# A recurrence's preparation by tiles: counts and banks per product, three products on GpSimd, tables loaded in the projection before it

### Which function is being tuned?

```python
def rwkv_mix(zr, z_prev0, wkv0, lp):
    z_prev = jnp.concatenate([z_prev0[:, None, :].astype(zr.dtype), zr[:, :-1]], axis=1)
    xs = zr + (z_prev - zr) * lp['rwkv_mu']
    r, k, v, wl, al, gl = jnp.split(xs, RWKV_SPLITS, axis=-1)
    w = -jax.nn.softplus(-(lp['rwkv_w0'] + jnp.tanh(wl) @ lp['rwkv_w_up'])) - 0.5
    a = jax.nn.sigmoid(lp['rwkv_a0'] + al @ lp['rwkv_a_up'])
    g = jax.nn.sigmoid(gl) @ lp['rwkv_g_up']
    heads = lambda t: t.astype(f32).reshape(B, T, RWKV_HEADS, HEAD_DIM)
    kk = heads(k * lp['rwkv_k_k'])
    kk = kk / jnp.maximum(jnp.sqrt(jnp.sum(kk * kk, -1, keepdims=True)), 1e-12)
    k = k * (1.0 + (a - 1.0) * lp['rwkv_k_a'])
    r_h, k_h, v_h, a_h = heads(r), heads(k), heads(v), heads(a)
    decay = jnp.exp(-jnp.exp(heads(w)))
    ...
    bonus = jnp.sum(r_h * k_h * lp['rwkv_r_k'], -1, keepdims=True) * v_h
    o = (on + bonus.reshape(B, T, RWKV_WIDTH)) * g
```

### What does the change do?

All tables (up, keep, masks, ident2) are asked for in the projection stage, into tiles that live through the recurrence; three of the chunks' tiles take the place of up and keep once those have been used. In the preparation every product of two matmuls has a number and one of three pairs of banks in turn; it waits for the reader of the third product before it. The key sums come before g, the bonus sums before the spread. The squares of the keys and two of the last four products go from VectorE to GpSimd, and the three exponentials wait for the difference of the running sums instead of the bonus sums.

```diff
 def project_stage(...):
                 sp.dma_start(shift[1].rearrange("p c s -> p (c s)"), k.d["shift"]).then_inc(prev_in, 16)
+            for tile, source in early:
+                sp.dma_start(tile, source).then_inc(k.r.early_in, 16)
             for n in range(ring, ntiles):
...
 def rwkv_prepare_stage(k):
+        prods = k.sb(ctx, "prods", [P, 4, T])
+        W, A, SUM, G, BONUS, UNIT = 0, 4, 8, 9, 13, 17
+        pair = lambda i: 2 * (i % 3)
...
         def _(sp):
-            sp.dma_start(up.rearrange("p c s -> p (c s)"), k.d["up"]).then_inc(loaded, 16)
-            sp.dma_start(keep[:], k.d["keep"]).then_inc(loaded, 16)
+            sp.wait_ge(r.early_in, 16 * len(r.early))
...
         def _(dve):
-            nc.vector.tensor_tensor(tmp, kk[:], kk[:], ALU.mult).then_inc(v_at, 1)
-            dve.wait_ge(s_at, S.at("sw"))
             for n in range(4):
+                dve.wait_ge(act_took, W + n + 1)
                 last = nc.vector.tensor_tensor_scan(cum[:, n, :], keep[:], sw[:, n, :], 0.0, ALU.mult, ALU.add)
...
+            for n in range(4):
+                nc.vector.scalar_tensor_tensor(out=prods[:, n, :], in0=xs[:, n, :], scalar=k.par("r_k", n),
+                                               in1=r.ht[:, n, :], op0=ALU.mult, op1=ALU.mult).then_inc(prodded, 1)
+            dve.wait_ge(act_took, SUM + 1)
             ch.link(nc.vector.tensor_scalar(norms[:], norms[:], 1e-12, None, ALU.max))
+            nc.vector.reciprocal(norms[:], norms[:]).then_inc(inverted, 1)
             for n in range(4):
+                dve.wait_ge(made, BONUS + n + 1)
+                nc.vector.tensor_tensor(halves(r.bonus[:, n, :]), k.pair(pair(BONUS + n)), halves(xs[:, 8 + n, :]),
+                                        ALU.mult).then_inc(dve_took, 1)
...
             for n in range(4):
+                dve.wait_ge(made, UNIT + n + 1)
+                nc.vector.tensor_tensor(halves(kk[:, n, :]), k.pair(pair(UNIT + n)), halves(kk[:, n, :]),
+                                        ALU.mult).then_inc(dve_took, 1)
+            dve.wait_ge(dve_took, 8)
+            ch.link(nc.vector.tensor_tensor(r.bt[:], r.bt[:], kk[:], ALU.mult))
+            dve.wait_ge(raised, 3)
             nc.vector.tensor_copy(r.ends[:, :, 0:NCH], tmp[:, :, CH - 1:SEQ:CH])
             nc.vector.tensor_copy(r.ends[:, :, NCH:], tmp[:, :, SEQ + DEC_SEQ - 1:T:DEC_SEQ])
-            nc.vector.tensor_tensor(r.rt, r.rt, tmp, ALU.mult)
             nc.vector.tensor_tensor(kk[:], kk[:], sw, ALU.mult)
-            nc.vector.tensor_tensor(r.bt[:], r.bt[:], cum, ALU.mult)
-            nc.vector.tensor_tensor(r.ht, r.ht, cum, ALU.mult).then_inc(v_at, 1)
+            ch.link(nc.vector.tensor_tensor(r.bt[:], r.bt[:], cum, ALU.mult))
+        def _(pool):
+            pool.wait_ge(keyed, 1)
+            nc.gpsimd.tensor_tensor(tmp, kk[:], kk[:], ALU.mult).then_inc(squared, 1)
+            pool.wait_ge(prodded, 4)
+            pool.wait_ge(raised, 2)
+            nc.gpsimd.tensor_tensor(r.ht, r.ht, cum, ALU.mult).then_inc(mixed, 1)
+            nc.gpsimd.tensor_tensor(r.rt, r.rt, tmp, ALU.mult).then_inc(mixed, 1)
+            pool.wait_ge(mixed, 2)
...
         def _(act):
+            for first, dst, bias in ((W, sw, "w0"), (A, r.bt, "a0")):
                 for n in range(4):
+                    act.wait_ge(made, first + n + 1)
+                    nc.scalar.activation(halves(dst[:, n, :]), k.pair(pair(first + n)), ACT.Sigmoid,
+                                         bias=k.par(bias, n)).then_inc(act_took, 1)
+            act.wait_ge(made, SUM + 1)
+            nc.scalar.activation(halves(norms[:]), k.pair(pair(SUM)), ACT.Sqrt).then_inc(act_took, 1)
+            for n in range(4):
+                act.wait_ge(made, G + n + 1)
+                nc.scalar.activation(halves(r.g[:, n, :]), k.pair(pair(G + n)), ACT.Copy).then_inc(act_took, 1)
-            act.wait_ge(e_at, E.at("bonussum"))
+            act.wait_ge(differed, 1)
             nc.scalar.activation(tmp, cum, ACT.Exp, scale=-DECAY).then_inc(raised, 1)
+            act.wait_ge(raised, 1)
+            nc.scalar.activation(cum, cum, ACT.Exp, scale=DECAY).then_inc(raised, 1)
+            nc.scalar.activation(sw, sw, ACT.Exp, scale=-DECAY).then_inc(raised, 1)
...
         def _(pe):
+            def begin(i):
+                if i >= 3:
+                    before = i - 3
+                    if before < BONUS:
+                        pe.wait_ge(act_took, before + 1)
+                    else:
+                        pe.wait_ge(dve_took, before - BONUS + 1)
+            # in order: product(W + n), product(A + n), the key sums, product(G + n),
+            # product(BONUS + n) after prodded, product(UNIT + n) after inverted
...
 def rwkv_chunks_stage(k):
-            sp.dma_start(c.masks.rearrange("p m t -> p (m t)"), k.d["masks"]).then_inc(loaded, 16)
-            sp.dma_start(c.ident2, k.d["ident2"]).then_inc(loaded, 16)
...
-            pe.wait_ge(loaded, 32)
...
-            dve.wait_ge(loaded, 32)
```

More of the change, by code:

```diff
@@ L299, in rest, with project_stage @@
                                        ALU.subtract).then_inc(self.lowered, 1)
-def project_stage(k, weights, ntiles, gain, rhs, dst, gates=None, shift=None):
+def project_stage(k, weights, ntiles, gain, rhs, dst, gates=None, shift=None, early=()):
     nc = k.nc
@@ L467, in rwkv_prepare_stage @@
         xs = r.xs
+        up, keep = r.up, r.keep
         last9 = k.sb(ctx, "last9", [P, RCOLS, 9])
-        up = k.sb(ctx, "up", [P, 2, 512])
-        keep = k.sb(ctx, "keep", [P, T])
+        prods = k.sb(ctx, "prods", [P, 4, T])
         norms = k.sb(ctx, "norms", [P, T])
[L472 to L476, removed]
+        W, A, SUM, G, BONUS, UNIT = 0, 4, 8, 9, 13, 17
+        low, made, act_took, dve_took = k.sems(ctx, "low", "made", "act_took", "dve_took")
+        kept9, keyed, squared, differed, prodded, inverted, raised, mixed, stored, chain = k.sems(
+            ctx, "kept9", "keyed", "squared", "differed", "prodded", "inverted", "raised", "mixed", "stored", "chain")
         sw, cum, tmp = Z[:, 0:4, :], Z[:, 4:8, :], Z[:, 8:12, :]
         kk = r.kt
+        pair = lambda i: 2 * (i % 3)
         block = ctx.enter_context(nc.Block())
@@ L483, in _ @@
         def _(sp):
-            sp.dma_start(up.rearrange("p c s -> p (c s)"), k.d["up"]).then_inc(loaded, 16)
-            sp.dma_start(keep[:], k.d["keep"]).then_inc(loaded, 16)
-            sp.wait_ge(v_at, V.at("last"))
+            sp.wait_ge(r.early_in, 16 * len(r.early))
+            sp.wait_ge(kept9, 1)
             sp.dma_start(k.d["out_shift"], last9.rearrange("p c s -> p (c s)")).then_inc(stored, 16)
@@ L492, in _ @@
             ch = Chain(dve, chain)
-            nc.vector.tensor_copy(last9[:], Z[:, 0:RCOLS, SEQ - 1:T:DEC_SEQ]).then_inc(v_at, 1)
-            dve.wait_ge(loaded, 32)
-            dve.wait_ge(v_at, V.at("last"))
+            nc.vector.tensor_copy(last9[:], Z[:, 0:RCOLS, SEQ - 1:T:DEC_SEQ]).then_inc(kept9, 1)
             for n in range(4):
                 last = nc.vector.tensor_scalar(kk[:, n, :], xs[:, 4 + n, :], k.par("k_k", n), None, ALU.mult)
-            ch.link(last)
-            nc.vector.tensor_tensor(tmp, kk[:], kk[:], ALU.mult).then_inc(v_at, 1)
@@ L501, in _ @@
-            dve.wait_ge(s_at, S.at("sw"))
+            last.then_inc(keyed, 1)
+            dve.wait_ge(r.early_in, 16 * len(r.early))
+            dve.wait_ge(kept9, 1)
             for n in range(4):
+                dve.wait_ge(act_took, W + n + 1)
                 last = nc.vector.tensor_tensor_scan(cum[:, n, :], keep[:], sw[:, n, :], 0.0, ALU.mult, ALU.add)
             ch.link(last)
-            nc.vector.tensor_tensor(sw, cum, sw, ALU.subtract).then_inc(v_at, 1)
-            dve.wait_ge(s_at, S.at("aa"))
+            nc.vector.tensor_tensor(sw, cum, sw, ALU.subtract).then_inc(differed, 1)
@@ L508, in _ @@
             for n in range(4):
+                dve.wait_ge(act_took, A + n + 1)
                 last = nc.vector.tensor_scalar(r.bonus[:, n, :], r.bt[:, n, :], -1.0, k.par("k_a", n), ALU.add, ALU.mult)
             ch.link(last)
-            nc.vector.scalar_tensor_tensor(out=r.ht, in0=r.bonus[:], scalar=1.0, in1=xs[:, 4:8, :],
-                                           op0=ALU.add, op1=ALU.mult).then_inc(v_at, 1)
-            dve.wait_ge(s_at, S.at("rooted"))
+            ch.link(nc.vector.scalar_tensor_tensor(out=r.ht, in0=r.bonus[:], scalar=1.0, in1=xs[:, 4:8, :],
+                                                   op0=ALU.add, op1=ALU.mult))
@@ L515, in _ @@
+            for n in range(4):
+                nc.vector.scalar_tensor_tensor(out=prods[:, n, :], in0=xs[:, n, :], scalar=k.par("r_k", n),
+                                               in1=r.ht[:, n, :], op0=ALU.mult, op1=ALU.mult).then_inc(prodded, 1)
+            dve.wait_ge(act_took, SUM + 1)
             ch.link(nc.vector.tensor_scalar(norms[:], norms[:], 1e-12, None, ALU.max))
-            nc.vector.reciprocal(norms[:], norms[:]).then_inc(v_at, 1)
```

(84 more changed lines are left out.)

### Where does the old version spend its time?

The page is one execution under the profiler, slowest core; times in us unless marked ns, Lnnn a source line. Parts: engine busy times, 40 slices in busy tenths (PEclk is TensorE's granted clock), DMA queues, the critical chain, the costliest instruction groups (busy, mean ns, idle before and its releaser), DMA issues. The chain is left out here.

```text
span 2903.8 us, 51463 instructions
## 1 busy us (share of the span) xinstructions
PE 2569.2 (88%) x20574; PEld 2165.9 (75%) x20574; DVE 1443.5 (50%) x3149; ACT 1030.4 (35%) x1819; POOL 896.8 (31%) x782
## 2 busy tenths in 40 slices
PE   7984887898866998799999988799999999999969
PEld 6973885686545978799999877667777777677748
DVE  3354444314744224479999855344444444444443
ACT  2012111223622020134444466444444444444432
POOL 0000000000000000001111555577777777777710
PEclk9986997897976999899999999899999999999989
DMA  3210000522212220156656444899999999999932
GB/s 118 81 34 21 4 4 18 184 83 69 64 35 66 66 88 30 58 176 186 184 183 186 144 173 173 294 344 349 337 336 344 345 350 337 335 346 358 342 129 69
DMA packets 206886, 511.22 MB, mean 176 GB/s; under 512 B 31938, under 2 KB 99010, under 8 KB 205186
## 3 DMA queue, kind: packets, MB, share of 16 engines
q1 hardware_dynamic: 150338, 340.04, 34.8%
q0 software_dynamic: 56320, 167.98, 16.0%
HBM read 463.49 MB, written 48.56 MB: 176 GB/s over the span
## 5 line engine op out<-in xcount | busy, mean ns | idle before, releaser
L2335 POOL TENSOR_TENSOR wide<-wide,sif 128x2048 f32<-128x2048 f32 (+1 forms) x10 | 52.7, 5267 | 1580.8 <-DVE wide L2451 1580.8
L2585 POOL DMA_INDIRECT dots<-dots,place x320 | 373.7, 1168 | 125.8 <-issue 97.2
L2589 POOL DMA_INDIRECT v_row<-in_peer_v,expert x320 | 367.0, 1147 | 97.5 <-issue 97.5
L2720 DVE TENSOR_TENSOR v_lo<-v_raw,v_hi 128x1024 fp32r<-128x1024 f32 x128 | 157.1, 1227 | 367.9 <-ACT v_hi L2669 367.9
L2200 PE MATMUL ps<-h_hi,u_hi 128*128 128x320 f32 x1024 | 321.5, 314 | 10.7 <-DVE u_lo L2357 10.7
L2200 PE MATMUL ps<-h_lo,u_hi 128*128 128x320 f32 x1024 | 317.5, 310 | 0.0
L2200 PE MATMUL ps<-h_hi,u_lo 128*128 128x320 f32 x1024 | 317.4, 310 | 0.0
L2611 PE MATMUL ps<-h_hi,u_hi 128*128 128x256 f32 x1024 | 300.6, 294 | 11.5 <-DVE u_lo L2715 11.5
L2611 PE MATMUL ps<-h_lo,u_hi 128*128 128x256 f32 x1024 | 292.4, 286 | 0.0
L2611 PE MATMUL ps<-h_hi,u_lo 128*128 128x256 f32 x1024 | 292.2, 285 | 0.0
L2611 PEld LDWEIGHTS ps<-h_hi,u_hi 128*128 128x128 f32 x1024 | 197.8, 193 | 87.0 <-issue 70.2
(11 more groups left out here) (489 smaller groups left out, 5257.9 us busy)
## 6 DMA issues: line engine op xcount, KB each, us to landing
u_raw<-in_peer_u SPq DMA_DIRECT2D x256, 512.0 KB
v_raw<-in_peer_v SPq DMA_DIRECT2D x128, 512.0 KB
dots<-dots SPq DMA_DIRECT2D x128, 160.0 KB, 1.8
g<-gate_matrix SPq DMA_DIRECT2D x32, 512.0 KB, 8.0
wt<-in_w_in SPq DMA_DIRECT2D x24, 512.0 KB, 3.6
pages<-in_cmp_pages SPq DMA_DIRECT2D x64, 128.0 KB, 2.0
kv_pages<-in_sel_pages SPq DMA_DIRECT2D x64, 128.0 KB, 2.0
wt<-in_w_zg SPq DMA_DIRECT2D x16, 512.0 KB, 3.6
```

Source lines behind the costliest of these rows:

```text
L2335: nc.gpsimd.tensor_tensor(hot4, hot4, which, ALU.mult).then_inc(numbered, 1)
L2585: nc.gpsimd.indirect_dma_start(dots[:, s:s + 1], None, dots_flat, bass.IndirectOffsetOnAxis(f.place[:, s:s + 1], 0)).then_inc(d_got[s % SL ...
L2589: nc.gpsimd.indirect_dma_start(v_row(s), None, v_rows, bass.IndirectOffsetOnAxis(f.expert[:, s:s + 1], 0)).then_inc(v_got[s % SLOTS], 16)
L2720: nc.vector.tensor_tensor(v_lo[:, j % 2], v_raw[:, j % RV], v_hi[:, j % 2].bitcast(F32), ALU.subtract).then_inc(v_parted, 1)
```

### How fast was the old version?

| | before |
|---|---|
| time, median of 3 runs | 2902.8 us (2902.58 to 2910.75) |
| span of the profiled execution | 2903.8 us |
| the preparation, from ScalarE's first work in it to its first in the chunks | 195.8 to 278.5 us: 82.7 us |
| busy in that stretch | TensorE 39.34, VectorE 42.11, ScalarE 18.16, GpSimd 0.00 us |
| granted TensorE clock in that stretch, mean | 0.64 of full speed |

### What did the forecast say?

Engines taking turns, not their own work, were taken to bound the preparation; 2902.8 - 42.7 (stage) - 2.9 (chunks) is 2857, with friction 2860 us. TensorE staying low gives 2875, the strongest way to no gain about 2900.

### What happened to the run time?

The kernel now needs 1.4% less time.

| | before | after |
|---|---|---|
| time, median of 4 runs | 2902.69 us (2901.55 to 2910.75) | 2866.31 us (2862.28 to 2869.17) |
| ratio after to before | | 0.986, 95% interval 0.9839 to 0.9881 |
| span of the profiled execution | 2903.8 us | 2860.5 us |
| preparation, ScalarE's first work in it to its first in the chunks | 82.75 us | 45.07 us |
| the same start to VectorE's first copy in the chunks | 86.06 us | 45.80 us |

The kernel is 36 us faster by the medians. The profiled execution lost 43.3 us, and 41.0 us of that are gone when the prompt attention starts. The code from there to the end is the same in both kernels and takes 2213.5 and 2211.2 us in their profiles; in the six profiles of this study it takes from 2206.3 to 2214.7 us. A scatter of that size covers the difference between 36, 41 and 43 us, so what follows compares stretches of the preparation and not whole times.

The account below looks back on a forecast made before the run.

Parts of the forecast that it names:

- What bounded the stage: Preparation: no engine's own work bounds it; engines take turns by groups of four tiles, and TensorE works lower after idling.
- Tables: Preparation and first chunk: early tables remove waits of 4.0 us at the start and 2.9 us before the first chunk.
- TensorE's chain: Preparation: w and a about 14 us, sixteen other tile products 16 us, last spread out about 31 us after the start.
- VectorE behind the spread: End of the preparation: VectorE needs some 9 us for a last multiplication, three products and two small copies.
- friction with GpSimd: Preparation: some friction between GpSimd and VectorE moves the forecast time from 2857 to 2860 us.
- What the work on GpSimd gave: Preparation: three products of 2.56 us go to GpSimd, leaving VectorE 42.1 - 7.7 = 34.4 us.
- GpSimd's price: End of the preparation: GpSimd's last two products take an estimated 5.9 us each, ending at about the same moment as VectorE.
- the rival of a threefold slowing: Preparation: GpSimd and VectorE slow each other threefold, three GpSimd products take 53 us; about 2900 us, thought very unlikely.
- The sum: Whole kernel: stage from 82.7 to about 40 us, 2.9 us less at the chunks: 2857, with friction 2860 us.

### Why the prediction of the time held, and which of its steps missed

**The main cause.** The engines took turns in the preparation, and the change made them overlap: in the traces the time from the stage's start (ScalarE's first work in it) to the first chunk fell from 86.1 to 45.8 us, by 40.3 us, and the medians of the whole kernel by 36. With only the tables loaded early that stretch takes 79.6 us. With the new order of the work (the earlier exponentials with it) but counts and banks by group it takes 59.9, and with counts and three bank pairs by tile but the old order 62.7; with both, 45.8. The steps from 79.6 are thus 19.7 us for the order, 16.9 for the tiles and 33.8 for both, so neither does it alone. All three steps were run with GpSimd's products. With group counts these held VectorE for 1.4 us and spared it 5.1 us of work at its end; in the old order they held it for 7.8 us and spared it 5.1. An estimate without them is 16.0 us for the order and 19.6 for the tiles. Counts by tile and their banks were undone together, so the share of each is open; so is that of each move in the order.

**What bounded the stage.** The prediction said that no engine's work bounds it, only the turns and the lower clock that follows each idle time. For the kernel before that was right but for the word each: there the key sums ran at the full clock, 4.12 us for 16 matmul records, behind an idle time of 2.46 us.

```profile
230.63 4.12 PE L257 MATMUL ps<-z,gather 128*128 128x288 f32 x16 [2.46 <-ACT g L552]
```

With tables early but turns left, w and a took 8.0 us each, twice the 4.0 us that a group takes at the full clock, and the stage's clock stayed at 0.65; in the changed kernel both together took 11.6 us, the mean was 0.76, and in the 11 us behind them TensorE ran without a gap at 1.00. In the changed kernel, though, VectorE's own work comes near to bounding the stage: it is busy for 39.4 of 45.1 us.

**Tables.** Forecast were 4.0 us at the start and 2.9 at the first chunk, together 6.9; the tables alone gave 6.45. The 4.0 us were VectorE's wait; TensorE's first product came 2.9 us earlier.

**TensorE's chain.** Forecast were 14 us for w and a, 16 for the other sixteen tile products, fed without long gaps, with the reciprocal of the key norms early, and the last spread 31 us after the start. This is the step whose mechanism missed. The spread was out at 32.7 us, and what set that was VectorE's chain. w and a were quicker than thought (11.6), the key sums and g took 4.15 and 4.04, and the root of the key sums was there at 212.84 us. But VectorE had its products for the bonus in front and worked without a gap from 199.99 to 223.59 us; the reciprocal was done only at 220.81, 25.2 us after the start. The last bonus sum needs a bank that VectorE frees behind the reciprocal, and the spread needs the reciprocal itself, so TensorE stood idle for 2.6 us, and the spread took 5.7 us instead of 4.0. A slower TensorE cost little there: in the run with all three products back on VectorE it needed 13.6 us for w and a and 6.0 for the key sums, so that the root came 3.9 us later after the start than in the changed kernel, and the reciprocal began only 0.4 us later (21.8 against 21.4).

**VectorE behind the spread.** Forecast were 9 us for a last multiplication, three products and two small copies, and 3 us of friction with GpSimd, a size that no row ahead of the result showed. VectorE needed 11.9 us (228.4 to 240.2), so the two terms together came out. The friction was a single wait: the product of bt and kk stood still until GpSimd's product was done, 5.76 us instead of 2.56, and that difference is 3.2 us; with all products on VectorE it took 2.56. GpSimd's last two products were to end at about the same moment as VectorE; GpSimd was done 7.7 us before it. Earlier one of the scans was held in the same way, 2.98 us instead of 1.33, but there VectorE waits for ScalarE anyway: with all products on VectorE the scans ended 10.7 us after the start, against 11.1 here. The remainder of VectorE's work was forecast well: its 39.4 us busy less these 3.2 and 1.65 us is 34.5, where 34.4 had been worked out.

**What the work on GpSimd gave.** The forecast took 7.7 us off VectorE's work, 5.1 of them at the stage's end, against the 3 us of friction. With the three products back on VectorE the preparation took 46.2 us instead of 45.1, so they gave 1.1 us. The squares (2.6 us) had cost nothing there, as VectorE waited for ScalarE behind them. Of the 5.1 us of the other two, 3.2 went for the wait of bt times kk. Another 0.7 went as that product began 33.6 us after the start instead of 32.9, behind a spread that took 5.7 us where it took 4.0 in that run.

What holds VectorE is shown only by its ends: in three kernels (changed, with counts by group, with the old order), with GpSimd's last product ending at 232.53, 245.39 and 250.68 us, the VectorE product issued beside it ended 2.41, 2.42 and 2.41 us later, as if it had begun at that moment. Products with one input in PSUM passed beside the same GpSimd work in their usual 0.76 us. The Trainium skill, "SBUF — State Buffer", section "Who interferes with whom", says that a VectorE instruction with two inputs in SBUF contends with a GpSimd instruction that reads SBUF; its section "Summary: rules for kernel authors" says that the second of the two to issue is blocked until the first is done. The trace agrees on both: in the changed kernel VectorE's product starts at 229.18 us, behind GpSimd's at 227.48, and ends behind it too.

**GpSimd's price.** Forecast 5.9 us for a product of 2304 columns, from a row of a product with a broadcast input; measured 5.05 and, for the squares, which read one tile twice, 4.03. So GpSimd was not slowed beside VectorE, as the rival of a threefold slowing had it; what stood still was VectorE. The Trainium skill, "GPSIMD Engine Reference", section "Elementwise — side-by-side cycle accounting", states 4497 ns for an addition of 2048 columns; an estimate from it by columns is 5.06 us, and the trace agrees for the products of two tiles.

**The sum.** Forecast was a stage of about 40 us, 43 with the friction, and 2.9 us less at the first chunk: some 42.6 us off, and 2860. The stage was 45.1 us. Of the missing 2.1 us, 1.7 are the later spread and 0.5 lie between VectorE's last product (240.2 us) and the stage's end (240.7). To the first chunk 40.3 us were gone, 2.3 fewer than forecast. The median was 2866.3, 6.3 us above the forecast; what lies beyond the 2.3 us is not traced to a cause and is within the scatter of the code behind the preparation. That the stage came so near was partly luck: the friction had no row behind it, and w and a, 2.4 us quicker than thought, made up for most of the 2.6 us in which TensorE stood idle.

### What carries over to other kernels?

Where engines take turns over groups, look for both cures: a count and a bank for each tile, and an order in which no engine's next input hangs on the slowest chain; here either alone left 14 to 17 us of 34 behind. Once the engines overlap, look for the engine whose own work has no gaps; here it was VectorE, and 3.9 us on TensorE's way to the reciprocal moved it by 0.4. Before work goes to an idle GpSimd, look at what VectorE does at that moment: here products with one input in PSUM ran beside it in their usual 0.76 us, products with both inputs in SBUF stood still, and of 7.7 us of work taken from VectorE the stage gained 1.1. Judge a change of one stage by that stage's length when the rest of the kernel scatters by 8 us.

### What did the runs show of the hardware?

In the changed kernel with the old order a VectorE copy of only 32 columns from SBUF to SBUF took 3.19 us instead of 0.19 while a GpSimd product ran, so a short copy can be held as well as a product. In the changed kernel one of the four scans was held too:

```profile
L504 DVE TENSOR_TENSOR_SCAN z<-low,z x4: 1326/1326/2977, 200.0 to 205.4; 128x576 f32<-128x576 f32 x4
```

The columns after the count are the least, median and longest duration in ns. The first scan began while GpSimd squared the keys (until 201.76 us) and took 2977 ns; the others took about 1326.

TensorE's clock rose at different times in like work. Behind the same idle time of 3.03 us the 32 matmul records of w and a took 11.62 us in the changed kernel and 13.63 with all products on VectorE, where the key sums behind them still took 6.03 us instead of 4.15. The runs do not show why.
